# Softmax weights times values for two heads in turn, on the two halves of the result partitions, and the transposes and scores of TensorE in another order

### What does this kernel compute?

```python
def window_attention(q, k, v, q_pos, k_pos, sinks):
    qg = q.reshape(b, n, tq, N_KV, GROUP, HEAD_DIM)
    s = jnp.einsum('bnqkgd,bnskd->bnkgqs', qg, k).astype(jnp.float32) * (HEAD_DIM ** -0.5)
    ...
    s = jnp.where(valid[:, None, None], s + bias, NEG)     # bias: -slope of the head * distance
    m = jnp.maximum(jnp.max(s, axis=-1, keepdims=True), sink)
    p = jnp.exp(s - m)
    p = p / (jnp.sum(p, axis=-1, keepdims=True) + jnp.exp(sink - m))
    o = jnp.einsum('bnkgqs,bnskd->bnqkgd', p.astype(v.dtype), v)
    return o.reshape(b, t, N_HEADS * HEAD_DIM)
```

### What does the change do?

`values` takes a pair of heads: it waits until the transposed weights of both are copied, and issues the seven products of the two heads in turn, the even head's to partitions 0 to 63 and the odd head's to 64 to 127. TensorE's list is written by pairs: turn(2m), scores(2m + 2), turn(2m + 1), scores(2m + 3), values of pair m. The lists of the other engines are unchanged.

```diff
@@ -836,22 +836,25 @@
                                                   prob[h % 2][:, (t + 1) * P:(t + 2) * P], ident[:, :])
                     ins.then_inc(prob_turned, 1)
 
-                def values(h):
-
-                    m, p, g = h // 2, 64 * (h % 2), h // 8
-                    pe.wait_ge(pt_ready, h + 1)
-                    if h == 0:
+                def values(m):
+
+
+                    g = m // 4
+                    pe.wait_ge(pt_ready, 2 * m + 2)
+                    if m == 0:
                         pe.wait_ge(dve_evac, evac(base["q"] + KD - 1))
-                    if h % 2 == 0 and m >= 2:
+                    if m >= 2:
                         pe.wait_ge(att_ready, m - 1)
                     for b in range(NBLK):
                         for t in ([0] if b == 0 else [2 * b - 1, 2 * b]):
                             kb = b if t == 2 * b else b - 1
-                            ins = nc.tensor.matmul(ps[p:p + 64, 2 + m % 2, b * P:(b + 1) * P],
-                                                   v_tok[:, kb, 64 * g:64 * g + 64],
-                                                   pt[h % 2][:, t * P:(t + 1) * P],
-                                                   start=t in (0, 2 * b - 1), stop=t == 2 * b)
-                    ins.then_inc(pv_done, 1)
+                            for i in range(2):
+                                ins = nc.tensor.matmul(ps[64 * i:64 * i + 64, 2 + m % 2, b * P:(b + 1) * P],
+                                                       v_tok[:, kb, 64 * g:64 * g + 64],
+                                                       pt[i][:, t * P:(t + 1) * P],
+                                                       start=t in (0, 2 * b - 1), stop=t == 2 * b)
+                                if t == 2 * (NBLK - 1):
+                                    ins.then_inc(pv_done, 1)
 
                 j0 = base["q"]
                 for m in range(KD):
@@ -865,15 +868,17 @@
                     if m == 6:
                         pe.wait_ge(v_tok_made, 1)
                         turn(0)
-                for h in range(N_HEADS + 1):
-                    if h + 2 < N_HEADS:
-                        scores(h + 2)
-                    if 0 < h < N_HEADS:
-                        turn(h)
-                    if h == N_HEADS - 1:
+                for m in range(N_HEADS // 2):
+                    if m > 0:
+                        turn(2 * m)
+                    if 2 * m + 2 < N_HEADS:
+                        scores(2 * m + 2)
+                    turn(2 * m + 1)
+                    if 2 * m + 3 < N_HEADS:
+                        scores(2 * m + 3)
+                    else:
                         sample_scores(0)
-                    if h >= 1:
-                        values(h - 1)
+                    values(m)
 
 
 
```

### Where does the old version spend its time?

The page is one execution under the profiler, slowest core; times in us unless marked ns, Lnnn a source line. Parts: engine busy times, 40 slices in busy tenths (PEclk is TensorE's granted clock), DMA queues, the critical chain, the costliest instruction groups (busy, mean ns, idle before and its releaser), DMA issues.

```text
span 1985.0 us, 35099 instructions
## 1 busy us (share of the span) xinstructions
PE 1953.0 (98%) x14489; PEld 1928.4 (97%) x14489; DVE 1495.6 (75%) x2150; ACT 962.9 (49%) x1507; POOL 58.6 (3%) x80
## 2 busy tenths in 40 slices
PE   6999999999999999999999999999999999999998
PEld 6999999999999999999999999999988999999998
DVE  7869669678889688588797884895476796875974
ACT  7536335337756345245554452453265663552542
POOL 0000000002200000000000000000010000000000
PEclk9999999999999999999999999999999999999999
DMA  3322222322222223223212322233200122232221
GB/s 140 110 80 107 86 86 86 107 75 80 81 88 85 83 88 110 92 87 107 75 69 86 107 86 86 89 115 107 84 22 1 65 102 90 87 107 69 102 96 59
DMA packets 55152, 172.70 MB, mean 87 GB/s; under 512 B 6320, under 2 KB 12752, under 8 KB 54976
## 3 DMA queue, kind: packets, MB, share of 16 engines
q1 hardware_dynamic: 52624, 165.50, 24.2%
q0 software_dynamic: 784, 3.04, 0.4%
q10 hardware_dynamic: 1584, 1.90, 0.3%
HBM read 167.72 MB, written 3.69 MB: 86 GB/s over the span
## 4 chain that ended last, share of the span: by engine, by line
PE 89%; DVE 6%; ACT 2%; issue 2%; ACTq 0%; POOL 0%; POOLq 0%; DVEq 0%
PE ps L591 45%; PE ps L564 39%; DVE gw L1430 1%; PE ps L825 1%; PE ps L850 1%; PE ps L932 1%; PE ps L835 1%; DVE raw L1460 1%; DVE rstd L1681 1%; DVE gw_f L1764 0%; PE ps L690 0%; DVE w_lo L1430 0%; DVE raw L1467 0%; ACT xs_hi L1150 0%; ACT w_hi L986 0%
## 5 line engine op out<-in xcount | busy, mean ns | idle before, releaser
L591 PE MATMUL ps<-xs_hi,gw 128*128 128x288 f32 x4928 | 995.5, 296 | 19.0 <-DVE gw L1430 15.8
L591 PEld LDWEIGHTS ps<-xs_hi,gw 128*128 128x128 f32 x4928 | 794.9, 188 | 22.4 <-DVE gw L1430 17.1
L591 PE MATMUL ps<-xs_lo,gw 128*128 128x288 f32 x2464 | 727.8, 295 | 0.0
L591 PEld LDWEIGHTS ps<-xs_lo,gw 128*128 128x128 f32 x2464 | 463.4, 188 | 0.3
L1430 DVE TENSOR_TENSOR gw<-raw,gw 128x1024 fp32r<-128x1024 f32 (+1 forms) x352 | 382.3, 1089 | 51.5 <-ACT gw L1008 31.6
L564 PE MATMUL ps<-act_hi,w_hi 128*128 128x288 f32 x1648 | 352.8, 296 | 0.9 <-DVE w_lo L1430 0.7
L564 PE MATMUL ps<-act_lo,w_hi 128*128 128x288 f32 x1648 | 352.7, 296 | 0.0
L564 PE MATMUL ps<-act_hi,w_lo 128*128 128x288 f32 x1648 | 352.6, 296 | 0.0
L986 ACT ACTIVATE w_hi<-raw 128x1024 fp32r<-128x1024 f32 (+1 forms) x140 | 141.2, 1009 | 379.5 <-PE ps L564 375.8
L564 PEld LDWEIGHTS ps<-act_hi,w_hi 128*128 128x128 f32 x1648 | 265.4, 189 | 1.3 <-issue 1.3
L564 PEld LDWEIGHTS ps<-act_lo,w_hi 128*128 128x128 f32 x1648 | 265.5, 189 | 0.0
(11 more groups left out here) (210 smaller groups left out, 1987.0 us busy)
## 6 DMA issues: line engine op xcount, KB each, us to landing
raw<-w_gu SPq DMA_DIRECT2D x176, 512.0 KB, 4.1
raw<-w_dn SPq DMA_DIRECT2D x32, 512.0 KB, 3.6
raw<-w_dn SPq DMA_DIRECT2D x32, 384.0 KB, 3.2
raw<-w_dn SPq DMA_DIRECT2D x32, 320.0 KB, 3.0
raw<-w_rec SPq DMA_DIRECT2D x20, 512.0 KB, 3.3
raw<-w_dn SPq DMA_DIRECT2D x32, 192.0 KB, 3.1
raw<-w_out SPq DMA_DIRECT2D x8, 512.0 KB, 3.3
raw<-w_q SPq DMA_DIRECT2D x8, 512.0 KB, 3.3
```

The lines of the kernel that those rows point to most:

```text
L591: ins = nc.tensor.matmul(ps[:, bank, 0:HT], gv(wt, w)[:, 0, p * P:(p + 1) * P], xb(xt, p, b)[:, 0, :], start=start and i == n == 0, stop=s ...
```

### How long did it take before?

| what | value |
|---|---|
| median of 3 runs | 1984.51 us (1984.27 to 1985.84) |
| span of the profiled execution, first to last instruction | 1985.0 us |
| TensorE busy in it | 1953.0 us (98%) |
| VectorE, ScalarE busy | 1495.6 us (75%), 962.9 us (49%) |
| stretch of the attention of the 512 tokens, about | 1448 to 1518 us of the span |
| share of TensorE in the chain that ended last | 89% |

### What happened to the run time?

The kernel now needs 2.0% more time.

The kernel after takes 2023.7 us (median of 4 runs, 2022.87 to 2024.94), the one before 1984.45 us (1984.27 to 1985.84): 1.0197 times as long, 95% interval 1.0183 to 1.0212, or 39.3 us more.

A forecast was written before the change was run, and what follows sets the result against it. The prediction took attention as bound by the path scores, maxima, division, transposes: about 20 us more at full clock, 49 at the fallen clock, half the heads at either, (20 + 49) / 2, about 34. It forecast 2017 us, 2002 to 2036.

The forecast's parts named there:

- TensorE sets the pace, 4.30 us a head: Attention of the 512 tokens, before: scores 1.71 us, transposes 0.92, products with values 1.67 follow without a gap on TensorE.
- The products of two heads may run side by side, up to 1.67 us a pair less: Attention's products with values: on different partition halves they could overlap, which alone would leave about 3.5 us a head.
- About 20 us for the order: Attention, turn(2) to turn(14): 6.02 us a head, 20.6 us more, last pair gives back about 1; 2004 us at full clock.
- the estimated 6.02: Attention, us a head at full clock: 5.10 from scores through maxima and division to transposes, plus 0.92 for the transposes.
- The clock falls for about half of the heads, some 14 us: Attention: clock 0.50 gives 8.4 us a head, 49 us more in all; half the heads at either level, about 34.
- The other way: Attention: maxima don't hold transposes up, VectorE's pace of 3.75 us a head rules, about 1977 us; faster had chance 0.03.
- its own sum, about 34 more: Whole kernel: (20 + 49) / 2, the mean of the added time at full clock and at clock 0.50.
- the order's term: Attention: the added time from the new order of scores and transposes at full clock, about 20 us.

### Why was the prediction right?

The main cause: the change moved the scores of head h + 1 from a whole turn ahead of the transposes of head h to right before them. VectorE takes the maxima of head h + 1 before it divides head h, and TensorE can't transpose head h before that. So scores, maxima, division and transposes, which had overlapped those of the neighbouring heads, became one chain, 6.22 us a head at full clock instead of 4.30. With this order alone, and the products head by head as before, the kernel took 2015.2 us against 1984.4, 30.8 of the 39.3 us more; with the order undone and the products still in turn, 1997.3 instead of 2023.7. The second cause is TensorE's clock, which falls while TensorE waits in that chain: with the waits filled by useless products the kernel took 2010.2 us, 13.5 less.

Point by point:

- *TensorE sets the pace, 4.30 us a head.* Right: in the chain of waits of before it was alone there from 1457 to 1506 us, and the time that the others need shows only when the order exposes it.
- *The products of two heads may run side by side, up to 1.67 us a pair less.* Right and without effect: 28 instructions took 1.68 us, 14 had taken 1.67. The time saved was taken from a stretch in which TensorE waits for VectorE, so it isn't on the path. Even with the old order put back it brought nothing: a pair took 9.04 us at full clock instead of 8.60, since the products of both heads then wait for the copies of the odd one (up to 1.1 us a pair) and the odd head's transposes for its division (up to 0.9).
- *About 20 us for the order: the steps of twelve heads get 20.6 us longer, the last pair gives back about 1.* Right in kind, a little too small. With TensorE's waits filled by added products, so that the granted clock stayed at 1.00, the twelve heads took 74.2 us against 51.95, so 22.3 and not 20.6. A head takes 6.22 us and not the estimated 6.02, because the estimate came from the last heads, where GpSimd had no more to do; the division there takes 1.08 us and in the middle 1.28 (below). The last pair gave back 0.96 us (19.48 us from turn(14) to the sample tokens' products before, 18.52 after). By the times of the whole kernel the filled kernel is 25.8 us slower than the one before; most of the difference to 22.3 is that the traced execution of before, against which the steps are counted, was 2.5 us longer than most of its others.
- *The clock falls for about half of the heads, some 14 us.* Right in kind and in size: 13.5 us, the difference between the kernel after and the same with TensorE's idle time filled. That it would be half of the heads was a guess without a reason, and to that extent the size is luck. The runs show the reason: the pattern is regular. After scores(2m + 2) TensorE has nothing to do until turn(2m + 1), since the products of a pair stand only behind the odd head's scores; there it stood idle for 3.5 us (0.00 of 2.00 us busy at 1490 to 1492), the clock fell, and the next scores took 3.30 us instead of 1.73. So the interval from an odd head's transposes to the next was 7.8 to 8.6 us, from an even one's 6.0 to 6.9.
- *The other way: the maxima don't hold the transposes up, and VectorE's pace gives 1977 us.* It did not come: after the change the transposes waited 24.4 us for the division and the maxima 45.7 us for scores, against 1.0 and 7.2 before.
- The forecast time was 2017 us, 32.5 more than before (its own sum, about 34 more, gives 2018.5); it became 39.3 more. Most of the missing 6.8 us is the order's term, 25.8 instead of 20 by the times of the whole kernel.

What the two parts of the change did to each other: the order alone costs 30.8 us, the products in turn alone 12.9, and both together 39.3. With the products in turn added to the new order, TensorE had half the work off the path, all of it behind the odd head's scores, and the mean clock went from 0.83 to 0.72. Against the filled kernel's 2010.2 us the order alone would owe about 5 us to the clock and both together 13.5; the first of these is an estimate from the times, since no run filled the waits of the order alone.

The Trainium skill, "TensorE: Matmul & The Clock Gate", Part 1, says that the throttled clock is the default state and that activity releases it. The filled kernel agrees: more work on TensorE, mean clock 1.00 instead of 0.72, 13.5 us less.

Not tried: another order in VectorE's list with the new order of TensorE (that its maxima hold the division up is read from the lists and the chain of waits), and the products of a pair a turn later in the old order, where they need not wait for the copies.

### What carries over to other kernels?

Before an instruction group is moved in one engine's list, write the lists of the others beside it: what had been one turn ahead is the slack that hides their work, and it doesn't show in busy shares. Look first whether the work that a change makes cheaper is still in the chain of waits once the order is the new one. And ask what TensorE does in the time that it gains: if it stands idle, the clock falls and what is left on the path gets up to twice as long, as here, where useless products made the kernel 13.5 us faster.

### What did the runs show of the hardware?

- Products for 64 result partitions each, on the two halves of the partitions, ran fully side by side when issued in turn: each instruction started within 0.02 us of its partner, and 28 took 1.68 us, as long as 14 of one head (1.67). The Trainium skill, "TensorEngine Tiling (Array Packing)", Key Properties, says that different tiles can load weights and multiply in parallel; the trace agrees. Issued head after head they overlapped only at the seam: in the kernel before, the products of the last two heads follow each other directly, their starts alternate only from 1516.43 to 1516.81 us, and the 28 instructions took 2.82 us instead of 1.68.
- VectorE's division of a head takes longer while GpSimd runs its multiplication of the distances. The timeline of the kernel after, a head with it and one without:

```profile
1530.35 0.85 POOL L2085 TENSOR_SCALAR ssum<-xs_hi_f 128x256 f32<-128x256 f32 x1 [7.57 <-DVE gw_f L1949]
1530.58 1.28 DVE L1958 TENSOR_SCALAR gw_f<-gw_f 128x128 f32<-128x128 f32 x4
...
1545.16 1.07 DVE L1958 TENSOR_SCALAR gw_f<-gw_f 128x128 f32<-128x128 f32 x4
```

  That is 0.21 us a head on the path, the part by which the chain had been estimated too short. All of it lies in one of the four instructions of the division: the second took 0.56 us instead of 0.35 and ended 0.14 us after GpSimd's, while the first, which also ran beside GpSimd's, took 0.29 us in both heads. The Trainium skill, "SBUF — State Buffer", "SBUF: two separate sides", says that GpSimd and some of VectorE's operations share a pair of ports, which the one that starts first holds for the whole instruction while the other waits. The trace agrees in part: the delay of the second instruction fits, that of the first is missing, and no run here took GpSimd's work away.
- The clock fell without a long standstill. With the old order put back and the products in turn, single waits of TensorE between 1461 and 1521 us were at most 1.1 us. Between 1504 and 1508 us it was busy for 2.03 of 4.00 us at full clock, and from 1508 to 1510 us the granted clock was 0.52 (the third number from the end):

```profile
1504.00:1508.00 4.00, 2.03 (x17) 1.36 (x17) 3.87 (x17) 3.44 (x14) 0.85 (x2) 1.00 0.02 4
1508.00:1510.00 2.00, 2.00 (x25) 2.00 (x22) 1.46 (x5) 1.96 (x9) 0.84 (x1) 0.52 0.00 0
```
